# Sample products turned round in the features' stage, and two small stages woven into it

## The edit

- In the features' stage the sample product is turned round: `w_blk` is the loaded side and the 11 columns of `h_small` move. It follows each block's product in the fourth part of 512 columns and leaves features on 128 partitions (`smallT`) and tokens in columns. What read rows of `small` now turns `smallT` with matmuls against the identity.
- `decay_tables` and `decode_delta` are gone as stages. Their steps stand at slots of the features' stage, the convolution and the norms on 128 partitions, with the states in the room of `raw`, loaded from position 25 on.
- The outer products are made four states at a time, with two buffers.
- After the last block the gate's rows and the delta rule's output are turned and stored.

The diff, cut; `key_values`, `delta_rows`, `outer_product`, `new_outputs`, `deltas` and the like hold the instructions of `decode_delta` in the same shapes, and the two removed functions are left out.

```diff
--- before.py
+++ after.py
...
@@ -513,6 +540,11 @@
             load_w(1)
             sp.dma_start(b_hot, d["bucket_hot"]).then_inc(S["bias_loaded"], 16)
             sp.dma_start(b_rel, d["rel_table"]).then_inc(S["bias_loaded"], 16)
+            sp.dma_start(ext_rows, d["state_conv"].rearrange("b j f -> (b j) f")).then_inc(S["ext_loaded"], 16)
+            sp.dma_start(a_row[:, :], d["a_log"].broadcast_to([P, G_HEADS])).then_inc(S["gate_rows"], 16)
+            sp.dma_start(dt_row[:, :], d["dt_bias"].broadcast_to([P, G_HEADS])).then_inc(S["gate_rows"], 16)
+            sp.dma_start(gn[:, :], d["gdn_norm"].broadcast_to([NB, GD])).then_inc(S["gn_loaded"], 16)
+            sp.dma_start(d["conv_sample"][:, 0:LAST - 1, :], d["state_conv"][:, 1:LAST, :]).then_inc(S["sample_stored"], 16)
             for t in range(CONV_W):
                 sp.dma_start(conv_w[:, t, :], d["conv_w"][t].rearrange("(b p) -> p b", p=P)).then_inc(cw_loaded, 16)
             for i in range(2, N_POS):
...
@@ -520,17 +552,31 @@
                 store(i - 2)
                 if i == 2:
                     bias()
+                if i == 22:
+                    sp.wait_ge(S["raw_rows"], 3)
+                    sp.dma_start(d["conv_prompt"], raw_rows[NB:NB + LAST, :]).then_inc(S["rows_stored"], 16)
+                    sp.dma_start(d["conv_sample"][:, LAST - 1, :], raw_rows[0:NB, :]).then_inc(S["rows_stored"], 16)
                 if i == 23:
                     lists()
+                if i == 25:
+                    for u in range(2):
+                        sp.wait_ge(low_stored[u], 16 * 6)
+                    sp.wait_ge(conv_step, 4 * (CONV_END - N_QI))
+                    sp.dma_start(st, d["state_ssm"].rearrange("n d e -> d n e")).then_inc(S["state_loaded"], 16)
                 if i == 24:
                     sp.wait_ge(S["flag_ready"], 1)
                     sp.dma_start(b0, d["bias_rows"][2 * P - 1].unsqueeze(0).broadcast_to([NB, HEADS])).then_inc(
                         S["b0_loaded"], 16)
             store(N_POS - 2)
+            sp.wait_ge(S["updated"], NS)
+            sp.dma_start(d["ssm_sample"].rearrange("n d e -> d n e"), st).then_inc(S["sample_stored"], 16)
             store(N_POS - 1)
             sp.wait_ge(S["att_ready"], 1)
-            sp.dma_start(d["mix"][SEQ:SEQ + NB, 0:512], att).then_inc(S["att_stored"], 16)
-            sp.wait_ge(S["att_stored"], 16)
+            sp.dma_start(d["mix"][SEQ:SEQ + NB, 0:512], att).then_inc(S["sample_stored"], 16)
+            sp.wait_ge(S["gdn_ready"], 1)
+            sp.dma_start(d["mix"][SEQ:SEQ + NB, 512:1024], g_out[:, :]).then_inc(S["sample_stored"], 16)
+            sp.wait_ge(S["sample_stored"], 64)
+            sp.wait_ge(S["rows_stored"], 32)
             for u in range(2):
                 sp.wait_ge(out_stored[u], 16 * (N_POS // 2))
                 sp.wait_ge(low_stored[u], 16 * 6)
...
             def turn_query():
                 pe.wait_ge(s_free, N_QI)
-                for h in range(IDX_HEADS):
-                    for i in range(2):
-                        last = pe.matmul(ps_m[64 * i:64 * i + 64, 256 + h * NB:256 + (h + 1) * NB],
-                                         keep["small"][0:NB, F_QI + h * DH:F_QI + (h + 1) * DH],
-                                         keep["ident"][0:NB, 0:NB], start=True, stop=True)
+                for i in range(2):
+                    for x in range(2):
+                        last = pe.matmul(ps_m[64 * i:64 * i + 64, 256 + 64 * x:320 + 64 * x],
+                                         keep["ident"][:, 64 * x:64 * x + 64], smallT[:, 4:12, 0:NB], start=True,
+                                         stop=True)
                 last.then_inc(S["q_turned"], 1)
+                pe.wait_ge(S["near_ready"], 4)
+                pe.wait_ge(dv, 15)
+                for k in range(NQIB):
+                    last = pe.matmul(ps_b[k // 4][0:NB, (k % 4) * P:(k % 4 + 1) * P], smallT[:, 4 + k, 0:NB],
+                                     keep["ident"][:, :], start=True, stop=True)
+                last.then_inc(S["qi_rows"], 1)
+
+            def turn_state_rows():
+                pe.wait_ge(S["ext_loaded"], 16)
+                for g in range(NGB):
+                    last = pe.transpose(ps_b[1][:, g * NB * LAST:(g + 1) * NB * LAST], ext_rows[:, g * P:(g + 1) * P],
+                                        keep["ident"][0:NB * LAST, 0:NB * LAST])
+                last.then_inc(S["ext_turned"], 1)
+
+            def sum_decays():
+                pe.wait_ge(S["near_ready"], 4)
+                pe.wait_ge(dv, 9)
+                pe.matmul(ps_sum[:, 0, :, :], keep["upper"][:, :], tab[:, :, 7, :], start=True, stop=True).then_inc(
+                    summed, 1)
+                pe.matmul(ps_sum[:, 1, :, :], keep["ones"][:, :], tab[:, :, 7, :], start=True, stop=True).then_inc(
+                    summed, 1)
+
+            def raw_row(k):
+                if k == 0:
+                    pe.wait_ge(S["weighted"], 4 * PAIRS)
+                    pe.wait_ge(s_free, CONV_END)
+                if k == 2:
+                    pe.wait_ge(S["raw_rows"], 1)
+                for g in range(4):
+                    last = pe.matmul(ps_b[k % 2][0:SMALL_ROWS, g * P:(g + 1) * P], smallT[:, 16 + 4 * k + g, :],
+                                     keep["ident"][:, :], start=True, stop=True)
+                last.then_inc(S["raw_turned"], 1)
+
+            def key_values(k):
+                if k == 0:
+                    pe.wait_ge(S["normed"], 3)
+                    pe.wait_ge(S["state_loaded"], 16)
+                    pe.wait_ge(S["diag_ready"], 1)
+                    pe.wait_ge(s_free, KV_AT // 16)
+                for n in range(8 * k, 8 * k + 8):
+                    last = pe.matmul(ps_m[:, 128 + n:129 + n], st[:, n, :], qkvT[:, 1, n:n + 1], start=True, stop=True)
+                last.then_inc(S["kv_ready"], 1)
+
+            def delta_rows():
+                pe.wait_ge(S["delta_ready"], 1)
+                pe.wait_ge(s_free, DROW_AT // 16)
+                pe.transpose(ps_m[0:NS, 0:P], qkvT[:, 1, :], keep["ident"][:, :])
+                pe.transpose(ps_m[0:NS, P:2 * P], dT[:, :], keep["ident"][:, :]).then_inc(S["rows_turned"], 1)
+
+            def outer_product(k):
+                pe.wait_ge(S["outer_ready"], k + 1)
+                if k < 2:
+                    pe.wait_ge(S["q_read"], NB)
+                else:
+                    pe.wait_ge(S["updated"], 4 * (k - 1))
+                pe.matmul(ps_b[k % 2][:, :], d_rows[:, 0, :], outer[k % 2][:, :, :], start=True, stop=True).then_inc(
+                    S["outer_done"], 1)
+
+            def new_outputs():
+                pe.wait_ge(S["updated"], NS)
+                pe.wait_ge(s_free, O_AT // 16)
+                for n in range(NS):
+                    last = pe.matmul(ps_m[:, 160 + n:161 + n], st[:, n, :], qkvT[:, 0, n:n + 1], start=True, stop=True)
+                last.then_inc(S["o_ready"], 1)
 
...
@@ -693,9 +811,9 @@
                     pe.wait_ge(s_free, SPLIT_END)
                 else:
                     pe.wait_ge(S["q_read"], b - 1)
-                for half in range(2):
-                    last = pe.matmul(ps_b[b % 2][64 * half:64 * half + 64, :], seq_of[:, b, :],
-                                     keep["small"][0:NB, F_Q:F_QI], start=True, stop=True)
+                for k in range(NQB):
+                    last = pe.matmul(ps_b[b % 2][:, k * P:(k + 1) * P], smallT[:, k, b:b + 1].broadcast_to([P, P]),
+                                     keep["ident"][:, :], start=True, stop=True)
                 last.then_inc(S["q_spread"], 1)
 
             def decode(at):
...
                     flip_rows((at - FLIP_AT) // 4)
+                if at == EXT_AT:
+                    turn_state_rows()
+                if at == DECAY_AT:
+                    sum_decays()
+                if at == SHARE_AT:
+                    pe.wait_ge(S["g_diag_ready"], 2)
+                    pe.wait_ge(s_free, SHARE_AT // 16)
+                    pe.matmul(ps_m[:, 64:64 + 2 * NS], keep["ones"][0:NB, :], g_diag[:, :, :, :], start=True,
+                              stop=True).then_inc(S["bc_spread"], 1)
+                if at in ROW_AT:
+                    raw_row(ROW_AT.index(at))
+                if at == SQ_AT:
+                    pe.wait_ge(S["qk_squared"], 1)
+                    pe.wait_ge(s_free, SQ_AT // 16)
+                    pe.matmul(ps_m[:, 64:64 + 2 * NS], keep["ones"][:, :], t1[:, 0:8, :], start=True,
+                              stop=True).then_inc(S["qk_summed"], 1)
+                if KV_AT <= at < KV_AT + 4:
+                    key_values(at - KV_AT)
+                if at == DROW_AT:
+                    delta_rows()
+                if OUTER_AT <= at < OUTER_AT + NS // 4:
+                    outer_product(at - OUTER_AT)
+                if at == O_AT:
+                    new_outputs()
+                if at == OSUM_AT:
```

(226 more changed lines are left out.)

308 lines of the change are left out of this document (72 added, 236 removed).

## The program it belongs to

```python
def _causal_conv(x_ext, w):
    T = x_ext.shape[1] - (CONV_W - 1)
    out = x_ext[:, 0:T] * w[0]
    for j in range(1, CONV_W):
        out = out + x_ext[:, j:j + T] * w[j]
    return jax.nn.silu(out)
...
    g = -jnp.exp(a_log.astype(jnp.float32)) * jax.nn.softplus(a_g.astype(jnp.float32) + dt_bias.astype(jnp.float32))
    beta = jax.nn.sigmoid(b_g.astype(jnp.float32))
...
def _gdn_recurrent(q, k, v, g, beta, S0):
    def step(S, xs):
        q_t, k_t, v_t, g_t, b_t = xs
        S = S * jnp.exp(g_t)[..., None, None]
        kv = jnp.einsum('bhd,bhde->bhe', k_t, S)
        delta = (v_t - kv) * b_t[..., None]
        S = S + jnp.einsum('bhd,bhe->bhde', k_t, delta)
        return S, jnp.einsum('bhd,bhde->bhe', q_t, S)
...
        conv_ext = jnp.concatenate([state_conv[l].astype(qkv.dtype), qkv], axis=1)
        qkv_c = _causal_conv(conv_ext, conv_w[l])
        gq, gk, gv, g, beta = _gdn_features(qkv_c, a_g, b_g, a_log[l], dt_bias[l])
        gdn, s_new = _gdn_recurrent(gq, gk, gv, g, beta, state_ssm[l])
        hs = _merge(hs, att, z_a, gdn, z_g, gdn_norm[l], w_out[l])
```

## Where the time went without the edit

| | |
|---|---|
| time, median of 3 runs | 3498.87 us (3490.72 to 3502.37) |
| the profiled execution | 3491.74 us |
| its span in the profile | 3490.0 us |
| granted TensorE clock, mean | 0.906 of full speed |
| busy: TensorE matmul, VectorE, ScalarE, GpSimd | 2812.3 us (81%), 1915.3 us (55%), 1252.6 us (36%), 414.2 us (12%) |

### Its profile

How to read it: one execution, slowest core, us unless ns; L and a number is a source line. 1 busy time by engine, 2 the same in 40 slices (tenths; PEclk the granted TensorE clock), 3 DMA queues, 4 the chain that set the end, 5 groups by cost and what they waited for, 6 DMA issues and landing times. The chain is left out here.

```text
span 3490.0 us, 40553 instructions
## 1 busy us (share of the span) xinstructions
PE 2812.3 (81%) x15273; PEld 1855.5 (53%) x15273; DVE 1915.3 (55%) x3303; ACT 1252.6 (36%) x2102; POOL 414.2 (12%) x518
## 2 busy tenths in 40 slices
PE   6997999999998994777777358787777777877778
PEld 3443445554445453777777344455555555555555
DVE  3330112235545305555555328889897888989842
ACT  0000001221110012222222005776768576786863
POOL 0001000000004101134323101110000000000000
PEclk9998999999998997999999657898988888998889
DMA  3104222321131211011110146654433332222223
GB/s 94 58 33 110 91 91 97 103 73 42 55 109 20 85 43 53 10 31 49 43 31 20 44 94 164 162 138 123 122 85 85 80 88 76 79 67 64 79 67 106
DMA packets 259777, 267.33 MB, mean 77 GB/s; under 512 B 41075, under 2 KB 200499, under 8 KB 252398
## 3 DMA queue, kind: packets, MB, share of 16 engines
q1 hardware_dynamic: 247206, 239.06, 24.5%
q0 software_dynamic: 3840, 18.94, 1.7%
q10 hardware_dynamic: 8544, 6.83, 0.6%
HBM read 200.79 MB, written 63.98 MB: 76 GB/s over the span
## 5 line engine op out<-in xcount | busy, mean ns | idle before, releaser
L781 PE MATMUL ps_f<-hT,w_blk 128*128 128x512 f32 x1792 | 816.0, 605 | 19.9 <-DMA w_blk<-in_w_in 19.9
L781 PEld LDWEIGHTS ps_f<-hT,w_blk 128*128 128x128 f32 x1792 | 330.5, 191 | 395.9 <-issue 371.4
L2088 PE MATMUL ps_a<-kidxT,qi_tile 128*128 128x512 f32 (+3 forms) x1216 | 347.5, 426 | 120.1 <-DVE row_max L2383 76.0
L2199 ACT ACTIVATE relu<-ps_a 128x1024 f32<-128x1024 f32 (+5 forms) x352 | 276.3, 812 | 398.7 <-PE ps_a L2088 269.0
L2088 PEld LDWEIGHTS ps_a<-kidxT,qi_tile 128*128 128x128 f32 x1216 | 246.6, 219 | 202.3 <-DVE row_max L2383 95.0
L2306 DVE SCALAR_TENSOR_TENSOR score<-relu,val,score 128x1024 f32<-128x1024 f32 (+5 forms) x330 | 331.1, 1033 | 41.6 <-ACT relu L2199 33.7
L2111 PE MATMUL ps_a<-ident,logit 128*128 128x128 f32 x1088 | 168.3, 300 | 123.2 <-ACT relu L2199 58.0
L2312 DVE TENSOR_SCALAR_CACHE_REDUCE hit_dve<-score,mids 128x384 bf16<-128x384 f32 (+6 forms) x182 | 255.2, 1402 | 0.3
L2102 PE MATMUL ps_a<-keyT,q_tile 128*128 128x512 f32 (+3 forms) x640 | 207.4, 454 | 59.3 <-ACT probT L2228 33.3
L2208 ACT ACTIVATE hit_act<-score,mids 128x512 bf16<-128x512 f32 (+6 forms) x182 | 247.1, 1358 | 18.5 <-DVE half_delta L2357 17.5
L2383 DVE CUSTOM_DVE_ANT_0 logit<-ps_a,mask_bias 128x1024 f32<-128x1024 f32 (+7 forms) x192 | 170.9, 910 | 143.1 <-PE ps_a L2102 136.9
(11 more groups left out here) (434 smaller groups left out, 4202.8 us busy)
## 6 DMA issues: line engine op xcount, KB each, us to landing
w_out_blk<-in_w_out SPq DMA_DIRECT2D x272, 128.0 KB, 2.8
w_out_blk<-in_w_out SPq DMA_DIRECT2D x136, 256.0 KB, 3.0
featT<-out_stage SPq DMA_DIRECT2D x28, 1024.0 KB
qi_tile<-featT SPq DMA_DIRECT2D x56, 256.0 KB, 4.6
qi_tile<-feat_low SPq DMA_DIRECT2D x56, 256.0 KB, 5.4
w_blk<-in_w_in SPq DMA_DIRECT2D x24, 512.0 KB
feat_low<-raw SPq DMA_DIRECT2D x12, 1024.0 KB, 8.4
qkv_in<-featT SPq DMA_DIRECT2D x16, 768.0 KB
```

Of the source, the lines that this page charges most:

```text
L781: last = pe.matmul(ps[:, n, :], w_blk[:, u, b, :], hT[:, b, cols(n)], start=(b == 0), stop=(b == KB - 1))
L2088: last = pe.matmul(ps[:, c - c0:e - c0], qi[:, part, h, :], keep["kidxT"][:, c:e], start=part == 0, stop=part == 1)
L2199: act.activation(relu[k % 2][:, 0:c1 - c0], ps_a[place["i", t, h, n] % 3][:, 0:c1 - c0], ACT.Relu).then_inc(S["relu_done"], 1)
```

## A guess before measuring

The prediction took the features' stage as bound by TensorE, so woven work costs its time. Terms: -116 (removed stages) + 30 (added work) - 6 (turned products) + 6 (stalls) + 3 (tail) = -83 us, giving 3416 us, from 3396 to 3446.

## Timing with the edit

The edit saved 2.6% of the run time.

The kernel after takes 3402.62 us (median of 4 runs, 3398.66 to 3407.31); the kernel before, run beside it, 3495.76 us (median of 4, 3490.72 to 3502.37). The ratio is 0.974 with a 95% interval of 0.9726 to 0.9754: some 91 us less, between 86 and 96. The two medians by themselves are 93 us apart.

The account below looks back on a forecast made before the run.

Parts of the forecast that it names:

- Removed stages: Sample's delta rule between prompt's delta rule and attention, 104.0 us, and decay stage, about 12 us, leave the path: minus 116 us.
- The features' stage as a whole: Features' stage with its tail: 30 us added work, minus 6 us turned products, 6 us stalls, 3 us tail; 33 us longer.
- Work added to TensorE: Features' stage: key, outer and output products 7 us each, turning rows, states, queries and sums some 9 us; together 30 us.
- Halving: Features' stage: woven key, outer and output products take half their old time, as their old stage left TensorE mostly idle.
- The turning of rows outside the tail: Features' stage: turning raw rows, state rows, queries and sums at 122 ns per 128x128 step adds some 9 us.
- The turned sample products: Features' stage: 448 weight loads of 128x128 at 108 ns cost 48 us against 54.7, so minus 6 us.
- Stalls and tail: Features' stage: in-order TensorE queue stalls on woven steps, 6 us; longer tail behind the last block, 3 us.
- The strongest way to a slower kernel: Features' stage: thirty late hand-overs of 4 us and 190 ns weight loads, ending about 3530 us; slower by over 0.3%: 0.02.

## Looking back

### Why the prediction held, and where its terms were off

The kernel became 91 us faster by the ratio of 0.974 (3402.62 us against 3495.76, 93 us by these medians) because two serial stages of small dependent steps left the path: the sample's delta rule, 104.0 us, and the decay tables, 10.7 us. Their steps now run in the shadow of the features' matmuls, at a cost of 32.4 us in that stage. The prediction was 3416 us, between 3396 and 3446; the time lies in that range, 13 us below the forecast. Of these 13 us 3 are the starting point (3498.87 us in the forecast, 3495.76 beside the new kernel) and 10 the saving. The cause was tested from two sides. With the sample's delta rule simply left out the old kernel lost 109 us (104 to 115). With the same instructions on the same 128 partitions, but the second half of that rule run in a row at the end of the features' stage, the new kernel took 3429.40 us, ratio 0.981 in place of 0.974: 51.7 us more tail and 27.7 us less in the slots. In a row this half took 54.7 us against 59.7 in its old stage, so the new shape is worth 5 us and the place 24 us. For the first half, 41.8 us of convolution and norms that moved from 8 to 128 partitions, no run parts the two.

Point by point:

- **Removed stages.** Forecast 104 and about 12 us; the traces show 104.0 and 10.7.
- **The features' stage as a whole.** Forecast 33 us longer; it is 32.4 us longer in the two traces, and 30 to 36 us over six profiles (1016.1 to 1018.6 us with the old code, 1048.5 and 1052.3 us with the new). The parts below come to 33 us too, but in part by luck: the products were put 4 us too low and the stalls 4 us too high.
- **Work added to TensorE.** Forecast 30 us, of which 21 for key, outer and output products at half the time that they took in their own stage. Halving was right for the key products (13.81 us became 7.4), a little too hopeful for the others (8.8 and 9.0): 25.2 by the rows, and 27.7 us came out of the slots when they were moved away. They are cheaper where the granted clock is higher: it is 0.50 in the old stage and 0.98 in the features' stage, and run in a row at 0.54 the same key and output products took 11.13 and 13.81 us. The forecast gave as its reason that TensorE was mostly idle in the old stage; it was busy for half of it (50.73 of 104 us). It also took the 14.02 us of outer products for a span with waits on VectorE, but the row is busy time, with its one wait of 4.95 us ahead of it. The turning of rows outside the tail, forecast at 9 us, is about 8 once the query's turn, 2.0 us before and 0.5 after, is set off.
- **The turned sample products.** Forecast 6 us less, since each now loads 128x128 weights for 11 moving columns. By the starts 49 us replaced 54 us: 4 to 5 less. Eleven moving columns in place of 128 bought less than a tenth of the group's time: 120 ns an instruction with 128 columns (1.92 us for sixteen) became 110 ns with 11 and the larger load. By the Trainium skill, "TensorE: Matmul & The Clock Gate", section "LDWEIGHTS (loading the stationary operand)", a load's time is its columns divided by 1.2, 107 ns for 128 of them, whatever the rows. The trace agrees with it at a granted clock of 0.98, with 110 ns; at 0.50 an instruction with the same load and one moving column took 216 ns, twice as long, and there the measurement decides.
- **Stalls and tail.** Forecast 6 and 3 us; the added waits in the slots sum to 1.7 us. From the end of the block's last sample product to the next stage's first matmul it is 7.4 us now (1323.06 to 1330.5 us) and was 4.9 us (1295.95 to 1300.82 us), so the tail grew by 2.6 us. The slots leave enough distance between a product and its reader. The strongest way to a slower kernel, thirty hand-overs of 4 us and weight loads of 190 ns, did not come: the longest of the new waits was 0.8 us, and a load showed as 110 ns. Its 3530 us held the 120 us of waits alone; with 448 loads at 82 ns more it should have said 3567 us.
- **What the sum lacked.** It took the prompt's delta rule as unchanged. In the old kernel that stage began with an index table of GpSimd's, which VectorE's masks need, 10.0 us late; in the new one it is on time and the first matmul comes 9.9 us sooner behind the stage's start. This step of the forecast failed; that it failed toward a faster kernel was luck. The late start was there to be read, as 125.25 us of idle GpSimd put down to "issue", not to a releaser, and as a pair of `MODIFY_POOL_CONFIG` on its queue 9.9 us ahead of the table. One GpSimd instruction added in the decay stage took it away from the old kernel (ratio 0.9961), GpSimd's all-reduce over partitions replaced by a copy did too (0.9965), and with the decay stage put back into the new kernel it stayed away. The new kernel got rid of it since a power of the sample's delta rule now stands behind the all-reduce: the pair comes with it, at 1208.3 us, and the power waits for its input until 1304.1 us anyway. In the profiled runs 4.4 us of it were lost again in that stage at a lower granted clock.

With the measured terms the sum is -114.7 + 32.4 - 9.9 + 4.4 = -87.8 us, against 92.6 us between the spans of the two profiled runs. Of the other 4.8 us, 2.7 lie ahead of the features, where the profile of the old kernel is the odd one (284.7 us, in the six others 281.9 to 282.7). The last 2.1 us lie in the attention, whose cause stays open: it was 1423.1 to 1424.1 us in three kernels that have the sample's delta rule ahead of it and 1418.2 to 1421.2 us in four that have not; why was not tried.

### What to carry to other kernels

A serial stage of small dependent steps costs its chain; the same steps placed in the shadow of a stage bound by TensorE cost little more than their TensorE time, at the clock of that stage (0.98 here, 0.50 in their own), as long as each product is placed so far ahead of its reader that the in-order engine does not wait (at most 0.8 us for a newly woven step here). Price a matmul with few moving columns by its weight load, and price interleaved instructions by the distance between starts, not by busy time. When a stage starts late and the profile puts the idle time down to issue, look at what stands on its queue and what it did last, and give it a small instruction earlier, where nobody waits.

### What the runs showed of the hardware

- After a `partition_all_reduce` on GpSimd, the next GpSimd instruction (an index table here) came 7.5 to 10.0 us after its stage's start, once; the one behind it was on time. A pair of `MODIFY_POOL_CONFIG` stands on the queue 7.4 to 9.9 us ahead of the late instruction. With a copy in the all-reduce's place the pair and the delay were gone although the engine had been idle for 115.56 us. Where a power stood first behind the all-reduce, its pair ran right behind the all-reduce, it had a wait of 95.77 or 133.51 us, started within 0.1 us of its releaser's end, and the next stage was on time. So the delay passes inside that wait; how long it is there no row shows. The Trainium skill, "GPSIMD Engine Reference", section 2.1 "Instruction dispatch", says that the first call to a freshly loaded kernel additionally pays an instruction-memory load of about 6 us with no visible instruction. What is seen here has that form, with 7.4 to 9.9 us from the pair to the instruction; no run shows which code was loaded.
- 64 matmul instructions with 128x128 weights and one moving column took 13.81 us in a stage with a granted clock of 0.50 and 7.4 to 8.8 us in the features' stage at 0.98: 216 ns and 116 to 138 ns each.
- The prompt's delta rule ran the same 3,616 TensorE instructions in 458.30 us of busy time in one profile and 470.71 us in another, with granted clocks of 0.92 and 0.90. Its length was between 626.6 and 638.3 us in five kernels in which it did not start late.
